# One change to the order of work between the experts and the projections: the filter's products ahead of the gathered rows, its magnitudes among the token groups, the norm's sum directly behind the last group

## The chip, the core and the metric

The kernel runs on one core of a Trainium2 chip, in one launch. The metric is the device time of the launch in microseconds (us). The engines are TensorE (PE, matrix products and transposes), VectorE (DVE), ScalarE (ACT, functions from tables), GpSimd (POOL, here the issuer of gathers) and SyncE (SP, the issuer of most loads). Each works through its own queue in the order of the program and waits on semaphores for the others.

## The reference

Two transformer blocks follow each other on 512 tokens of width 1024. The first has attention, a convolution and a mixture of experts. The second has an attention with a context, a convolution with long implicit filters, and a large product-key memory. What matters here is the end of the first and the beginning of the second:

```python
# end of block one: each token adds the output of two experts
y = y + jnp.einsum('nef,efd->nd', act, w_down[sl])     # per group of experts
x = x + y
# begin of block two: norm over the features, then shift and scale
h = modulate(rmsnorm(x, norm_mix_g), sh1, sc1)
z = h @ w_in                                           # q, k, v, z_hy, gates
# the implicit filters, which need no token; two orders, forward and backward
h = (hmid @ w4).reshape(L, 2, 2, 512) * exp(-t01 * deltas)
k = concatenate([fwd, 0, bwd reversed])
k = k / (sum(abs(k), axis=0) + EPS)
kf = rfft(k, axis=0)
```

q and k of block two are normed per head and rotated.

## The kernel before

Tokens lie on the free axis: X holds the stream as 8 tiles of 128 features by 512 tokens, H the normed stream in the same shape. The experts write their rows to memory (`y_rows`); GpSimd then gathers for each group of 128 tokens two rows per token, eight gathers in all. The fourth group's two wait for the first group's weighing.

The work behind the experts is a list of steps, `ORDER2` (L330 to L336). VectorE, ScalarE and TensorE each go through the same list and do their own share of each step, in the functions `keys` and `filters`. The list is thus the order of three queues at once. Its steps:

- `kv`: keys and values of the context (TensorE).
- `cb q`, q = 0 to 3, a token group: VectorE weighs and sums the two gathered rows (`weigh`, of the next group also), TensorE transposes the sum (8 transposes, two banks), VectorE adds both halves to X, ScalarE squares the group (L1703) into one buffer, and VectorE reduces the squares over the features (`sum_squares`, L969) one group later.
- `xn`: the reduction of the last group, and on TensorE one product with ones that sums over the partitions (L2294).
- `hx`: mean and root (Ln and Exp on ScalarE, `root`), refinement on VectorE (`refine`), the eight operations that write H, and the shift on ScalarE (L1715).
- `k1`, `v1`, `qq 0` to `qq 5`, `ro`: keys, values and four query blocks (L2301, L2308, L2318), each with a norm (product L1988, `mean`, `root`, `head`) and a rotation (product L2324, `rotate`). Step `qq i` has block i, the norm product and root of the block before, and the head gain and the rotation product of the one before that.
- `fc o c`: for filter order o, one chunk of positions: a forward and a backward product of 64 rows (L2339) in banks 4 and 5, each emptied by VectorE with the decay. The bank must be emptied before the next chunk's product.
- `fa o i`: ScalarE takes four magnitudes into two alternating buffers (L1740), TensorE sums each with a product with ones into bank 3 (L2344).
- `fs o`: VectorE forms differences and sums (four operations of L592 and four of L600), adds EPS to the sum of magnitudes, ScalarE inverts it through Ln and Exp (L1744, L1746), VectorE refines it (two operations).
- `ff o f`: the filters' transform, 16 matmuls (L2358), emptied by VectorE.

The order before is, step by step:

```
kv fc00 cb0 fc01 cb1 fc02 cb2 fc03 cb3 fa00 xn fa01 hx fs0 k1 ff00 v1 ff01 qq0 fc10 qq1 fc11
qq2 fc12 qq3 fc13 fa10 qq4 fa11 qq5 fs1 ff10 ro ff11
```

Behind the list TensorE goes straight on with the projections of the long convolution (`hy_part`, L2375).

Of the kernel before, what the change touches and what calls it, by code (L numbers as in the profile page):

```python
# [7 lines left out]
S = 512  # L8
D = 1024
# [65 lines left out]
def program(nc, A, out):  # L75
# [11 lines left out]
    with ctx:  # L87
# [239 lines left out]
        slots.take("f1")  # L327


        ORDER2 = [("kv",), ("fc", 0, 0)]  # L330
        for q in range(4):
            ORDER2 += [("cb", q)] + ([("fc", 0, q + 1)] if q < 3 else [])
        ORDER2 += [("fa", 0, 0), ("xn",), ("fa", 0, 1), ("hx",), ("fs", 0)]
        fl_steps = [("ff", 0, f) for f in range(2)] + [("fc", 1, c) for c in range(4)] + [("fa", 1, 0), ("fa", 1, 1), ("fs", 1)] + [("ff", 1, f) for f in range(2)]
        ORDER2 += interleave([("k1",), ("v1",)] + [("qq", c) for c in range(6)], fl_steps, 1.2)
        ORDER2 += fl_steps[:1] + [("ro",)] + fl_steps[1:]  # L336

        CB_PRE = (2, 4, 8, 12)
        CB_ADD = (6, 10, 14, 16)
# [248 lines left out]
        def vector_program(eng):  # L588
# [412 lines left out]
            def keys(kind, i=0):  # L1001
                if kind == "cb":
                    combine(i)
                if kind == "xn":
                    sum_squares(3)
                if kind == "hx":
                    norm(11, 1.0 / D, S)
                    for k in range(8):
                        stt(H[:, k, :], X[:, k, :], G2[:, k:k + 1], NR, MUL, MUL).then_inc(s["h_v"], 1)
                    mean(12, 1.0 / 64, 256)  # L1010
                if kind == "k1":
                    head(12, KK[:, 512:768], 256, par("kg2", 0))
                if kind == "v1":
                    mean(13, 1.0 / 64, 512)
                if kind == "qq":
                    if i >= 2:
                        if i == 2:
                            dve.wait_ge(s["rope"], 48)
                        rotate(i - 2, QQ[:, i - 3, :] if i > 2 else KK[:, 0:512])
                    if i == 0:  # L1020
                        head(13, KK[:, 0:512], 512, par("kg2", 0))
                    if i >= 2:
                        head(12 + i, QQ[:, i - 2, :], 512, par("qg2", 0))
                    if 1 <= i < 5:
                        mean(13 + i, 1.0 / 64, 512)
                if kind == "ro":
                    rotate(4, QQ[:, 3, :])

            def filters(kind, o, i=0):
                at = 24 * o  # L1030
                if kind == "fc":
                    fw, bw = SB_[:, i, :], DB_[:, i, :]
                    dec = k4(slot["f2"][:, 0:2048])
                    dve.wait_ge(*full["f2"])
                    dve.wait_ge(s["md_mm"], 2 * NP)
                    dve.wait_ge(s["fl_mm"], at + 2 * i + 1)
                    fl_inc(tt(fw, bank[4], dec[:, i, :], MUL), ("bf", o, i))
                    dve.wait_ge(s["fl_mm"], at + 2 * i + 2)
                    fl_inc(tt(bw, bank[5], dec[:, i, :], MUL), ("bb", o, i))
                    if i == 0:  # L1040
                        dve.wait_ge(s["fl_v"], fl[0])
                        fl_inc(v.memset(bw[0:1, :], 0.0), ("td", o, 0))
                    else:
                        mark["td", o, i] = fl[0]
                if kind == "fs":
                    dve.wait_ge(s["fl_a"], 10 * o + 8)
                    for c in range(4):
                        fl_inc(tt(DB_[:, c, :], SB_[:, c, :], DB_[:, c, :], SUB))
                    dve.wait_ge(s["fl_v"], fl[0])
                    for c in range(4):  # L1050
                        fl_inc(stt(SB_[:, c, :], SB_[:, c, :], 2.0, DB_[:, c, :], MUL, SUB), ("sd", o))
                    dve.wait_ge(s["fl_mm"], at + 16)
                    fl_inc(ts(ft[1], bank[3], EPS, None, ADD), ("abs", o))
                    dve.wait_ge(s["fl_a"], 10 * o + 10)
                    fl_inc(stt(ft[1], ft[1], -1.0, FI, MUL, MUL))
                    dve.wait_ge(s["fl_v"], fl[0])
                    fl_inc(stt(FI, ft[1], 2.0, FI, ADD, MUL), ("inv", o))
                if kind == "ff":
                    kc, ks = KF[:, 8 * o + 2 * i:8 * o + 2 * i + 2, :], KF[:, 8 * o + 4 + 2 * i:8 * o + 6 + 2 * i, :]
                    even, odd, n = ft[0], FI2, at + 16 + 4 * i  # L1060
                    dve.wait_ge(s["cb_v"], 16)
                    dve.wait_ge(s["rope"], 48)
                    dve.wait_ge(s["fl_v"], mark["inv", o])
                    for x, (name, dst) in enumerate((("cos", kc), ("sin", ks))):
                        dve.wait_ge(s["fl_v"], fl[0])
                        dve.wait_ge(s["fl_mm"], n + 2 * x + 1)
                        fl_inc(tt(even, bank[4], FI, MUL), (name, "even", o, i))
                        dve.wait_ge(s["fl_mm"], n + 2 * x + 2)
                        fl_inc(tt(odd, bank[5], FI, MUL), (name, "odd", o, i))
                        if x == 0:  # L1070
                            dve.wait_ge(s["fl_v"], mark[name, "even", o, i])
                            fl_inc(tt(even, even, SKB[:, o * 512:(o + 1) * 512], ADD))
                        dve.wait_ge(s["fl_v"], fl[0])
                        fl_inc(tt(dst[:, 0, :], even, odd, ADD))
                        fl_inc(tt(dst[:, 1, :], *((odd, even) if x else (even, odd)), SUB))
                    mark["kf"] = fl[0]

            for kind, *i in ORDER2:
                if kind in ("fc", "fa", "fs", "ff"):
                    filters(kind, *i)  # L1080
                else:
                    keys(kind, *i)
# [396 lines left out]
        def scalar_program(eng):  # L1479
# [218 lines left out]
            def keys(kind, i=0):  # L1698
                if kind == "cb":
                    act.wait_ge(s["cb_v"], CB_ADD[i])  # L1700
                    act.wait_ge(s["nmm"], NOFF[11])
                    act.wait_ge(s["ph_v"], PV2 + i)
                    a.activation(TMP[:, 0:2 * S].rearrange("p (k n) -> p k n", k=8), X[:, :, i * 128:(i + 1) * 128], ACT.Square).then_inc(s["ph_a"], 1)  # L1703
                if kind == "hx":
                    root(11, S)
                    act.wait_ge(s["cb_v"], 16)
                    act.wait_ge(s["kv_mm"], 1)
                    a.activation(KK[:, 512:768], bank[0][:, 0:256], ACT.Copy).then_inc(s["kk_a"], 1)
                    act.wait_ge(s["kv_mm"], 2)
                    a.activation(VV[:, 4:6, :], bank[1][:, 0:256].rearrange("p (k n) -> p k n", n=128), ACT.Copy).then_inc(s["kk_a"], 1)  # L1710
                    act.wait_ge(s["nsq"], NOFF[12])
                    squares(12, [KK[:, 512:768]], 256, lambda i: (s["kk_a"], 1))
                    for k in range(8):
                        act.wait_ge(s["h_v"], 25 + k)
                        a.activation(H[:, k, :], H[:, k, :], ACT.Identity, bias=MOD[:, k, 0:1]).then_inc(s["hm_a"], 1)  # L1715
                    root(12, 256)
# [16 lines left out]
            def filters(kind, o, i=0):  # L1733
                if kind == "fa":
                    nn = 4 * i
                    for c in (2 * i, 2 * i + 1):
                        for x in (SB_, DB_):
                            act.wait_ge(s["fl_v"], mark["td", o, c])
                            act.wait_ge(s["fl_mm"], 24 * o + 8 + nn - 1 if nn >= 2 else 24 * o)
                            a.activation((ft[0], FI2)[nn % 2], x[:, c, :], ACT.Abs).then_inc(s["fl_a"], 1)  # L1740
                            nn += 1
                if kind == "fs":
                    act.wait_ge(s["fl_v"], mark["abs", o])
                    a.activation(FI, ft[1], ACT.Ln).then_inc(s["fl_a"], 1)  # L1744
                    act.wait_ge(s["fl_a"], 10 * o + 9)
                    a.activation(FI, FI, ACT.Exp, scale=-1.0).then_inc(s["fl_a"], 1)  # L1746

            for kind, *i in ORDER2:
                if kind in ("fc", "fa", "fs", "ff"):
                    filters(kind, *i)  # L1750
                else:
                    keys(kind, *i)
# [226 lines left out]
        def tensor_program(eng):  # L1979
# [379 lines left out]
                            ins.then_inc(s["fl_mm"], 1)  # L2359

            for kind, *i in ORDER2:
                if kind in ("fc", "fa", "fs", "ff"):
                    filters(kind, *i)
                else:
                    keys(kind, *i)
# [612 lines left out]
```

## Time and profile before

| | |
|---|---|
| median of 3 runs | 2714.17 us (2713.97 to 2717.03) |
| the profiled execution's own time | 2714.08 us |
| its span | 2712.3 us |
| TensorE busy | 2480.9 us, 91% |
| VectorE busy | 1712.5 us, 63% |
| ScalarE busy | 1044.2 us, 38% |
| GpSimd busy | 403.0 us, 15% |

The time is that of the whole launch, and the span that of its instructions. The shares are means over stages with different limits; the steps of the list above lie between about 807 and 978 us. In a timeline an operation's own time is shown; where two follow each other on one engine, the next starts a little before the shown end of the first. The end of a matmul is modelled.

### The profile page before, as it was taken

To read this page: it belongs to the slowest core of one execution; us is meant where nothing else is said; L and a number is where in the kernel's file an instruction comes from. 1 tells how busy PE (TensorE), PEld (TensorE's weight loads), DVE (VectorE), ACT (ScalarE), POOL (GpSimd) and SP (SyncE) were. 2 spreads that over 40 slices of the span, in tenths; PEclk is the share of its full clock that TensorE was granted. 3 is DMA by queue.
4 is the path that set the end of the run, shared out by engine and by line. 5 is a ranking of instruction groups with operands and counts; after the bars stand their busy time and mean duration, and the time that the engine had idled before them with its cause. 6 is when DMAs were issued, how large, how long until landed. Compare 5 with 4: busy or idle time off the path is not lost.

```text
span 2712.3 us, 31160 instructions
## 1 busy us (share of the span) xinstructions
PE 2480.9 (91%) x12293; PEld 1883.7 (69%) x12293; DVE 1712.5 (63%) x2974; ACT 1044.2 (38%) x1307; POOL 403.0 (15%) x299
## 2 busy tenths in 40 slices
PE   6998999587877989999989999989999999999996
PEld 4665676433333434577768999989999988777775
DVE  4524235412116556665642998889999478888886
ACT  4844532220104321377332433436555333333333
POOL 0100000000001000000000011232343134444430
PEclk9999999698986999999999999999999999999998
DMA  4443442499992100211122367769989799999992
GB/s 196 172 162 124 162 179 95 155 383 424 426 383 99 62 31 1 93 63 39 56 93 93 131 216 239 251 233 326 340 347 344 285 383 363 380 381 380 383 369 93
DMA packets 159215, 605.96 MB, mean 223 GB/s; under 512 B 13687, under 2 KB 79351, under 8 KB 126360
## 3 DMA queue, kind: packets, MB, share of 16 engines
q1 hardware_dynamic: 91104, 384.32, 37.8%
q0 software_dynamic: 42480, 154.68, 15.3%
q10 hardware_dynamic: 25480, 64.90, 6.1%
q8 instruction: 99, 1.62, 0.2%
q14 instruction: 52, 0.43, 0.0%
HBM read 533.08 MB, written 70.78 MB: 223 GB/s over the span
## 4 chain that ended last, share of the span: by engine, by line
PE 51%; DVE 21%; DMA 13%; issue 10%; ACT 4%; POOL 1%; ACTq 0%; SPq 0%; DVEq 0%; POOLq 0%
DVE window L592 6%; PE P L2544 4%; PE P L2545 4%; PE P L2546 4%; PE P L2200 4%; DVE part L592 3%; DMA ug<-in_v,sparse 3%; PE P L2375 3%; DVE ug L1375 3%; DMA H<-in_w_up 3%; PE P L2003 2%; DMA vg<-in_v,sparse 2%; PE P L2004 2%; PE P L2005 2%; DVE tmp L600 2%
## 5 line engine op out<-in xcount | busy, mean ns | idle before, releaser
L592 DVE TENSOR_TENSOR part<-raw,part 128x2048 fp32r<-128x2048 f32 x136 | 311.2, 2289 | 166.3 <-ACT part L1858 166.2
L2544 PE MATMUL P<-hr,part 128*128 128x384 f32 (+1 forms) x1136 | 397.8, 350 | 17.8 <-DVE part L592 17.1
L2546 PE MATMUL P<-hr,part 128*128 128x384 f32 (+1 forms) x1136 | 392.3, 345 | 0.0
L2545 PE MATMUL P<-hr,part 128*128 128x384 f32 (+1 forms) x1136 | 392.2, 345 | 0.0
L2663 POOL DMA_INDIRECT ug<-in_ur,sparse x128 | 177.5, 1387 | 1216.1 <-DVE window L1267 754.3
L2648 PE MATMUL P<-part,ge 128*128 128x512 f32 x768 | 301.8, 393 | 10.5 <-DVE part L592 9.8
L1858 ACT ACTIVATE part<-raw 128x2048 fp32r<-128x2048 f32 x136 | 260.5, 1915 | 101.7 <-PE P L2650 82.3
L2649 PE MATMUL P<-part,ge 128*128 128x512 f32 x768 | 299.1, 389 | 0.0
L2650 PE MATMUL P<-part,ge 128*128 128x512 f32 x768 | 298.9, 389 | 0.0
L2544 PEld LDWEIGHTS P<-hr,part 128*128 128x128 f32 x1136 | 215.3, 189 | 28.8 <-DVE part L592 22.9
L2545 PEld LDWEIGHTS P<-hr,part 128*128 128x128 f32 x1136 | 215.2, 189 | 4.8
L2546 PEld LDWEIGHTS P<-hr,part 128*128 128x128 f32 x1136 | 214.9, 189 | 4.9
L592 DVE TENSOR_TENSOR arena<-arena,P 128x512 f32<-128x512 f32 (+3 forms) x100 | 56.8, 577 | 207.6 <-ACT arena L1634 135.4
L2648 PEld LDWEIGHTS P<-part,ge 128*128 128x128 f32 x768 | 144.1, 188 | 49.0 <-DVE part L592 18.7
L1930 ACT ACTIVATE gt<-P 128x384 f32<-128x384 f32 x128 | 62.9, 492 | 296.8 <-PE P L2546 296.6
L1944 ACT ACTIVATE ge<-gin 128x384 fp32r<-128x384 f32 x128 | 65.5, 526 | 262.0 <-DVE gin L592 261.5
L2650 PEld LDWEIGHTS P<-part,ge 128*128 128x128 f32 x768 | 144.2, 188 | 30.2
L2649 PEld LDWEIGHTS P<-part,ge 128*128 128x128 f32 x768 | 144.2, 188 | 29.2
L1375 DVE SCALAR_TENSOR_TENSOR ug<-ug,ht 128x1024 f32<-128x1024 f32 x128 | 154.9, 1218 | 6.9 <-DMA ug<-in_ur,sparse 6.8
L2200 PE MATMUL P<-W,arena 128*64 128x512 f32 x384 | 124.8, 635 | 16.6 <-DMA H<-in_w_up 10.5
L592 DVE TENSOR_TENSOR window<-window 128x1024 bf16<-128x1024 bf16 (+6 forms) x198 | 118.4, 648 | 1.5
L2663 POOL DMA_INDIRECT vg<-in_v,sparse x64 | 101.6, 1588 | 116.0 <-DVE tmp L600 102.4
(359 smaller groups left out, 4483.7 us busy)
## 6 DMA issues: line engine op xcount, KB each, us to landing
raw<-in_u SPq DMA_DIRECT2D x64, 1024.0 KB, 5.3
raw<-in_vd SPq DMA_DIRECT2D x64, 1024.0 KB, 8.0
W<-in_w_up SPq DMA_DIRECT2D x24, 2048.0 KB, 18.3
W<-in_w_in SPq DMA_DIRECT2D x18, 2048.0 KB, 8.5
W<-in_ada_w SPq DMA_DIRECT2D x12, 2048.0 KB, 7.8
a_scratch<-gt ACTq DMA_DIRECT2D x128, 192.0 KB, 3.9
w_scratch<-window ACTq DMA_DIRECT2D x12, 2048.0 KB, 13.1
wr<-w_scratch SPq DMA_DIRECT2D x32, 768.0 KB, 13.4
```

The lines of the kernel that those rows point to most:

```text
L592: return v.tensor_tensor(out=out_, in0=in0, in1=in1, op=op)
L1375: v.scalar_tensor_tensor(out=UG[k % 4], in0=UG[k % 4], scalar=1.0, in1=HT0, op0=MUL, op1=MUL, accum_out=DOT[:, k:k + 1]).then_inc(s["ud_v" ...
L1858: a.activation(PART[n % 2][0], RAW[n % 2], ACT.Copy).then_inc(s["un_hi"], 1)
L2200: ins = t.matmul(bank[2 + i % 2][xs, :], XT[i % 2][:, k, xs], w[:, k, :], start=k == 0, stop=k == 7)
L2375: ins = t.matmul(bank[n % 2], w[:, k, (n % 4) * 128:(n % 4) * 128 + 128], H[:, k, :], start=k == 0, stop=k == 7)
L2544: t.matmul(b, wh[:, k, js], HR[0][:, k, lo:S], start=k == 0, stop=False)
L2545: t.matmul(b, wh[:, k, js], HR[1][:, k, lo:S], start=False, stop=False)
L2546: ins = t.matmul(b, wl[:, k, js], HR[0][:, k, lo:S], start=False, stop=k == 7)
L2648: t.matmul(b, gh[:, k, qs], wh[:, k, :], start=n == 0 and k == 0, stop=False)
L2649: t.matmul(b, gh[:, k, qs], wl[:, k, :], start=False, stop=False)
L2650: ins = t.matmul(b, gl[:, k, qs], wh[:, k, :], start=False, stop=n == 31 and k == 3)
L2663: return g.indirect_dma_start(out=dst, out_offset=None, in_=src, in_offset=bass.IndirectOffsetOnAxis(ap=idx, axis=0)).then_inc(sem_, 16)
```

## The change

The list is written out anew, and three of its steps are cut differently:

```
kv fc00 fc01 fc02 fc03 cb0 fa00 cb1 fa01 cb2 fl0 cb3 xn fd0 hx fi0 k1 v1 ff00 ff01 qq0 fc10 fc11
qq1 fc12 fc13 fa10 qq2 fa11 fl1 fd1 qq3 fi1 qq4 ff10 qq5 ro ff11
```

`fs` becomes three steps: `fl` (EPS on VectorE, then Ln and Exp on ScalarE), `fd` (the eight differences and sums) and `fi` (the two operations of the refinement). The mean of the norm moves from `hx` to `xn` on VectorE, the root from `hx` to `xn` on ScalarE. No instruction, load or gather is added or removed.

```diff
-        ORDER2 = [("kv",), ("fc", 0, 0)]
-        for q in range(4):
-            ORDER2 += [("cb", q)] + ([("fc", 0, q + 1)] if q < 3 else [])
-        ORDER2 += [("fa", 0, 0), ("xn",), ("fa", 0, 1), ("hx",), ("fs", 0)]
-        fl_steps = [("ff", 0, f) for f in range(2)] + [("fc", 1, c) for c in range(4)] + [("fa", 1, 0), ("fa", 1, 1), ("fs", 1)] + [("ff", 1, f) for f in range(2)]
-        ORDER2 += interleave([("k1",), ("v1",)] + [("qq", c) for c in range(6)], fl_steps, 1.2)
-        ORDER2 += fl_steps[:1] + [("ro",)] + fl_steps[1:]
+        ORDER2 = [("kv",)] + [("fc", 0, c) for c in range(4)]
+        ORDER2 += [("cb", 0), ("fa", 0, 0), ("cb", 1), ("fa", 0, 1), ("cb", 2), ("fl", 0), ("cb", 3), ("xn",), ("fd", 0), ("hx",), ("fi", 0)]
+        ORDER2 += [("k1",), ("v1",), ("ff", 0, 0), ("ff", 0, 1), ("qq", 0), ("fc", 1, 0), ("fc", 1, 1), ("qq", 1), ("fc", 1, 2), ("fc", 1, 3)]
+        ORDER2 += [("fa", 1, 0), ("qq", 2), ("fa", 1, 1), ("fl", 1), ("fd", 1), ("qq", 3), ("fi", 1), ("qq", 4), ("ff", 1, 0), ("qq", 5), ("ro",), ("ff", 1, 1)]
...
                 if kind == "xn":
                     sum_squares(3)
+                    mean(11, 1.0 / D, S)
                 if kind == "hx":
-                    norm(11, 1.0 / D, S)
+                    refine(11, S)
...
-                if kind == "fs":
+                if kind == "fl":
+                    dve.wait_ge(s["fl_mm"], at + 16)
+                    fl_inc(ts(ft[1], bank[3], EPS, None, ADD), ("abs", o))
+                if kind == "fd":
                     dve.wait_ge(s["fl_a"], 10 * o + 8)
                     for c in range(4):
                         fl_inc(tt(DB_[:, c, :], SB_[:, c, :], DB_[:, c, :], SUB))
                     dve.wait_ge(s["fl_v"], fl[0])
                     for c in range(4):
                         fl_inc(stt(SB_[:, c, :], SB_[:, c, :], 2.0, DB_[:, c, :], MUL, SUB), ("sd", o))
-                    dve.wait_ge(s["fl_mm"], at + 16)
-                    fl_inc(ts(ft[1], bank[3], EPS, None, ADD), ("abs", o))
+                if kind == "fi":
                     dve.wait_ge(s["fl_a"], 10 * o + 10)
...
+                if kind == "xn":
+                    root(11, S)
                 if kind == "hx":
-                    root(11, S)
...
-                if kind == "fs":
+                if kind == "fl":
                     act.wait_ge(s["fl_v"], mark["abs", o])
```

## Rows read from the trace of the kernel before

**Rows 1.** Windows of all engines, busy time by engine; the first line names the columns

```profile
core 0: us, PE busy (x) PEld busy (x) DVE busy (x) ACT busy (x) POOL busy (x), PEclk, DMA share, GB/s
...
825.20:852.40 27.20, 20.24 (x46) 10.61 (x47) 23.80 (x26) 5.27 (x6) 2.60 (x2) 0.50 0.26 91
852.40:866.00 13.60, 9.61 (x19) 3.43 (x17) 2.72 (x4) 8.56 (x13) 0.00 (x0) 0.88 0.00 1
866.00:978.00 112.00, 99.32 (x262) 44.60 (x263) 75.28 (x119) 46.53 (x59) 0.00 (x0) 0.96 0.10 38
978.00:1107.00 129.00, 127.84 (x321) 58.65 (x320) 74.13 (x96) 15.63 (x27) 0.00 (x0) 1.00 0.05 17
```

**Rows 2.** The chain that ended last, whole execution: start us, us, what

```profile
850.92 5.83 PE P L2344 x8
...
866.08 5.39 DVE H L600 x8
...
888.39 7.14 PE P L2308 x64
...
933.62 6.87 PE P L2318 x16
...
977.72 34.35 PE P L2375 x80
```

**Rows 3.** Timeline of TensorE: start us, us, line, operation, count, idle before

```profile
818.11 1.95 PE L2339 MATMUL P<-arena 64*128 64x512 f32 x4 [1.13 <-issue]
...
829.38 3.78 PE L2339 MATMUL P<-arena 64*128 64x512 f32 x4
...
867.74 9.37 PE L2301 MATMUL P<-H,W 128*128 128x512 f32 x16 [1.97 <-ACT H L1715]
...
943.19 1.13 PE L2344 MATMUL P<-ft,cst 128*128 128x512 f32 x2
...
960.30 12.53 PE L2358 MATMUL P<-arena,W 128*128 128x512 f32 x24 [3.02 <-DVE arena L600]
```

**Rows 4.** Timeline of VectorE: start us, us, line, operation, count, idle before

```profile
825.29 0.75 DVE L596 TENSOR_SCALAR arena<-arena 128x1024 f32<-128x1024 f32 x1 [3.86 <-DMA arena<-y_rows,arena]
...
826.08 1.28 DVE L600 SCALAR_TENSOR_TENSOR arena<-arena 128x1024 f32<-128x1024 f32 x1
...
833.20 0.69 DVE L592 TENSOR_TENSOR arena<-P,W 128x512 f32<-128x512 f32 x1 [1.01 <-PE P L2339]
...
835.79 1.28 DVE L592 TENSOR_TENSOR X<-X,P 128x512 f32<-128x512 f32 x2
...
850.38 1.91 DVE L969 TENSOR_REDUCE tmp<-tmp 128x128 f32<-128x1024 f32 x1 [1.18 <-ACT tmp L1703]
...
871.72 2.49 DVE L592 TENSOR_TENSOR arena<-arena 128x512 f32<-128x512 f32 x4
...
946.54 1.42 DVE L600 SCALAR_TENSOR_TENSOR tmp<-tmp 128x512 f32<-128x512 f32 x2
```

**Rows 5.** Windows of TensorE alone: busy us (instructions), granted clock, DMA share, GB/s

```profile
821.00:822.00 1.00, 0.00 (x0) 0.55 0.97 410
...
829.00:846.00 17.00, 17.00 (x39) 0.50 0.21 63
...
855.00:856.00 1.00, 1.00 (x3) 0.88 0.00 0
...
961.00:962.00 1.00, 1.00 (x2) 0.52 0.00 0
```

**Rows 6.** Timeline of ScalarE: start us, us, line, operation, count, idle before

```profile
849.29 1.06 ACT L1703 ACTIVATE tmp<-X 128x1024 f32<-128x1024 f32 x1 [3.11 <-DVE tmp L969]
...
850.25 0.61 ACT L1740 ACTIVATE ft<-arena 128x512 f32<-128x512 f32 x1
...
861.95 1.28 ACT L1494 ACT_TABLE_LOAD   x1
```

More of the change, by code:

```diff
@@ L1078, in vector_program @@
             for kind, *i in ORDER2:
-                if kind in ("fc", "fa", "fs", "ff"):
+                if kind in ("fc", "fa", "fl", "fd", "fi", "ff"):
                     filters(kind, *i)
@@ L1748, in scalar_program @@
             for kind, *i in ORDER2:
-                if kind in ("fc", "fa", "fs", "ff"):
+                if kind in ("fc", "fa", "fl", "fd", "fi", "ff"):
                     filters(kind, *i)
@@ L2361, in tensor_program @@
             for kind, *i in ORDER2:
-                if kind in ("fc", "fa", "fs", "ff"):
+                if kind in ("fc", "fa", "fl", "fd", "fi", "ff"):
                     filters(kind, *i)
```

## The prediction

> **What bounds the kernel now.** I read the page first, then windows of the stretch between the experts and the projections, then the chain, then the queues of TensorE, VectorE and ScalarE there. The reader is to see that this stretch, 818 to 978 us, is the only one touched, and that it has no single bound. From 825.2 to 852.4 VectorE is busy 23.8 of 27.2 us: the token groups [rows 1]. From 852.4 to 866.0 nobody is: TensorE 9.6 of 13.6, VectorE 2.7. From 866 to 978 TensorE has 99.3 of 112.0, and from 978 to 1107 it has 127.8 of 129.0 [rows 1]. The chain enters that last stretch at 977.72 through TensorE's queue [rows 2]; the next weight loads wait for products there, not for a time of day. So whatever moves 977.72 moves the end, one to one. I count the shift of 977.72.
>
> Two moments measure it: the first H operation, 866.08 [rows 2], and 977.72. Between them lie 111.6 us.
>
> **The filter's products ahead of the rows.** Products fc 0,0 to 0,3 are four chunks. One chunk (4 matmuls with 64 rows) takes 1.95 us at the full clock, 3.78 at half [rows 3]. The first starts at 818.11 as before. VectorE must empty both banks before the rows' first multiply, which is behind them in its queue; before, it started as the gather landed, at 825.29 [rows 4]. The last chunk's start to VectorE's next operation is 2.6 us at full clock and 4.4 at half (829.38 to 833.81, where the multiply before followed the evacuation starting 833.20) [rows 3, 4]. All at the full clock: chunks start at 818.1, 820.05, 821.95, 823.9, multiply at 826.5. But the clock drops to half at about 821.5 [rows 5], after 1.95 us of such products and a pause. I take half from there: chunks at 820.05, 822.3 (the drop falls into the one before), 826.05, multiply at 830.5. I choose it because in 829 to 846 TensorE was busy 17.00 of 17.00 us with just these products and transposes, and was granted 0.50 throughout [rows 5]. Call the start W: 830.5, bound 826.5.
>
> By the Trainium skill ("TensorE: Matmul & The Clock Gate", "What's actually happening") the clock goes by how busy the engine is, and activity releases the throttle. Taken literally W would be 826.5, since TensorE would be busy from 818 on; the row of 17.00 busy us at 0.50 is against it.
>
> **Magnitudes among the groups.** In every queue the order is cb0, fa, cb1, fa, cb2, fl, cb3. A group is on VectorE: weigh 2.0 (0.75 and 1.28), two additions 1.2, reduction 1.8 to the next operation (1.91 as shown) [rows 4]; ScalarE squares it in 1.06 and takes a magnitude in 0.61 [rows 6]. Four magnitudes feed four ones-products. TensorE's matmuls stay in order, so the transposes of the next group now stand behind them. From W:
> - weigh 0 to 2.0, weigh 1 to 4.0, additions 0 to 5.2, square 0 to 6.3, first magnitude to 6.9, first ones-product at 7.0.
> - four ones-products: 5.83 us in the chain before, from 850.92, the clock rising under way at about 855.1 [rows 2, 5]. All at full they are 3.7 (943.19, 0.93 each with their waits) [rows 3], all at half 7.5 (twice). I take 5.83, as TensorE again comes from a pause. Transposes 1 then start at 12.8, half of them done 13.3.
> - VectorE was done with weigh 2 at 7.2: it stands 6.1 us before additions 1. Queued behind them are reduction 0, weigh 3 and all else. Additions 1 to 14.6, reduction 0 to 16.4, weigh 3 to 18.3.
> - square 1 must wait for reduction 0, as both use one buffer: 16.5 to 17.5. Magnitudes, products 18.1 to 23.9, additions 2 from 24.4 to 25.6: another 6.1 us stand. Reduction 1 to 27.4.
> - fl: 0.6 on VectorE, additions 3 to 29.2, reduction 2 to 31.0. ScalarE after square 2 (28.6) has load 1.28, Ln, load 1.28, Exp: to 32.4, so square 3 comes 1.3 us later than reduction 2 lets it. Reduction 3 ends at 35.4.
> Before, the same distance was 825.29 to 852.3, 27.0 us [rows 4]. Six evacuations of 0.6 have left it, 12.2 us of standing and the 1.3 have entered it. With both rounds at full clock it is 31.3, with both at half 38.8.
>
> Each table load there shows as 1.28 us, with the Exp 0.01 us behind it [rows 6]. The Trainium skill ("ScalarE: Activation LUTs", "What ACT_TABLE_LOAD costs") gives 2.66 us for a switch, drain and load. By that, fl's two switches would put square 3 another 2.8 us later; the rows show the load alone, so the sum has none of it.
>
> **The norm.** The sum's product goes straight behind reduction 3; before it queued behind four ones-products (5.83), and ScalarE's Ln behind the last magnitude, so the distance to H was 866.08 - 852.3 = 13.8 us [rows 2]. Now: product and hand-over 2.0 at half clock (1.0 at full), mean 0.6, then fd's eight operations 4.85 (four take 2.49 [rows 4]) stand ahead of the refinement on VectorE; ScalarE's Ln, load, Exp (2.6) hide behind them. Refinement 2.2 (0.71 each [rows 4]). Sum 9.6. This saves 4.2 us; without fd in between it would save 6.4.
>
> First H operation: 830.5 + 35.4 + 9.6 = 875.5, 9.4 later than before.
>
> **From H to the projections.** Before: k1's 9.37 us [rows 3], and TensorE open 12.7 us in all [rows 1], 3.0 of it ahead of 960.30, where it waited for the filter's eight operations on VectorE, and most of the rest behind its first inversion; after that pause the clock fell, and 24 matmuls took 12.53 us instead of 10.3, which is three times the 6.87 of 16 halved [rows 2, 3, 5]. The new order removes most: fd, fi are done before k1 ends. Counted from H: k1 1.7 to 11.0; the norm's product now stands straight behind k1, copy and square 1.3 open; v1 7.1, ff 0,0 and 0,1 6.9 each, query block 0 6.9 (rows of 7.14 and 6.87 [rows 2]), two chunks 3.9: 44.8; norm, block 1, rotation 8.6; two chunks and four ones-products 7.6: 61.0; norm, block 2 7.8; then magnitudes stand behind block 2's copy and square on ScalarE (0.6 and 0.63 [rows 6]), 1.9 after block 2, so the last ones-products run 70.8 to 74.5. So far this is 3.2 us open.
>
> Now the new wait. From F = 74.5: VectorE has fl, fd (5.5), rotation 1 (1.9), head 15 (2.8: refinement 2.1, gain 0.7), mean 16, to 10.9. TensorE has norm 16, block 3 to 7.8, and must wait for head 15 at 10.3 to rotate: 2.5 open. ScalarE's root 16 needs mean 16 and stands ahead of block 3's copy and square, so norm 17 starts at 14.7: 3.5 open. VectorE has fi (1.4), rotation 2, head 16 to 17.0: rotation product there, 1.4 open. ff 1,0 takes 6.9. VectorE empties it 2.1 later, and only then has rotation 3 and head 17 (4.8), for which the product in front of ff 1,1 waits: 7.0 open. At full clock all through ff 1,1 ends at F + 39.5. After 2.6 us of work in 10, and again after 7 us of nothing, I expect half clock as after 957: 2.2 us on ff 1,0, 0.9 and 0.9 on single products, 1.2 on the last. F + 44.8, against 25.4 with no wait (the products alone). H to projections 119.3 against 111.6: 7.7 later.
>
> **Sum.** 9.4 + 7.7 = 17.1 us. The profiled execution took 2714.08 us with a span of 2712.3; the median of the runs is 2714.17, the same. 2714.1 + 17.1 = 2731.2. The added loads, gathers and transfers are none; the fourth group's gather is issued when weigh 0 is done, 8 to 11 us before weigh 3, which starts at W + 16.4, so it stays covered.
>
> **Rivals.** A change of 0.2% (5.4 us) is about what a measurement of this kernel can tell from none.
> - *The clock holds.* If the products and hand-overs keep 2.4 GHz: W 826.5, groups 31.3, norm 8.6, H at 866.4, end 866.4 + 74.5 + 39.5 = 980.4. That is +2.7: 2716.8, no change. For it: only 3.0 us of pause precede the fall at 961, so falls depend on little. Against: the same, since pauses of 4 and 7 us are worse. 0.10.
> - *The transposes are not held.* If groups run on while ones-products wait, 12.2 us go: 17.1 - 12.2 = 4.9, 2719.0, no change. Against: TensorE's order in all rows is the program's. 0.04.
> - *The tail is TensorE's alone (faster).* If VectorE's and ScalarE's work after the last magnitudes hides behind block 3 and ff 1,0, H to projections is 74.5 + 25.4 = 99.9, 11.7 less than before. It decides when H comes less than 6.3 us late; with W = 826.5 it comes 5.4 late: -6.3 and 2707.8. For it: most of TensorE's open time before, 12.7 us, is really removed. Against: the three queues as written. With W = 830.5 it gives -2.3, no change. 0.08.
>
> **How the numbers follow.** The forecast, slower by 17 us, has 0.78, the held clock 0.10, the transposes 0.04, the tail 0.08. Slower is 0.78 and 0.01 of the two that end at no change, whose own sizes may be off: 0.79; the same 0.13; faster 0.08. Its own range is 2722 to 2735: W at 826.5 takes 4.0 off, rounds at full clock 4.1, a full-clock tail 5.3, rounds at half add 3.4. For 8 in 10 the range reaches down to the held clock: 2716 to 2736.
>
> **What would show it.** Right: the rows' first multiply at 830 rather than 825; two idle spells of about 6 us on VectorE put down to TensorE's transposes, before the second and third additions; first H operation near 875; no ones-product between reduction 3 and the norm's product; an idle spell of some 7 us on TensorE ahead of the last rotation's product. Wrong: H at or before 866, or a TensorE without gaps from the last magnitudes to the projections; either takes about half of the sum away.

## The result, and the profile after

The changed kernel took 2731.36 us (median of 4, 2728.33 to 2733.16) against 2714.61 for the kernel before beside it. The ratio over all runs is 1.0053, with a 95% interval of 1.0036 to 1.0071 (the two medians alone divide to 1.0062): slower by about half a per cent, 14 us, with 10 to 19 in the interval. The profiled execution took 2731.46 us, its span is 2729.7, 17.4 more than before. Its instructions are the same 31160.

The changed kernel's line numbers differ by a few from those before: its transposes are L2183, its filter products L2340, its ones-products L2345. In windows of all engines (columns as in [rows 1]) the stretches after are these; the borders are the rows' first multiply, the end of the last reduction, the first H operation and the start of the projections:

```profile
831.10:866.70 35.60, 16.78 (x48) 8.55 (x48) 20.73 (x22) 13.82 (x17) 2.22 (x2) 0.69 0.10 30
866.70:876.50 9.80, 3.30 (x4) 1.00 (x4) 7.54 (x12) 3.39 (x6) 0.00 (x0) 0.50 0.00 0
876.50:993.90 117.40, 100.19 (x261) 45.08 (x262) 69.69 (x109) 42.93 (x55) 0.00 (x0) 0.92 0.10 36
993.90:1123.00 129.10, 127.94 (x321) 58.74 (x320) 74.43 (x97) 15.62 (x27) 0.00 (x0) 1.00 0.05 17
```

The groups' stretch has grown from 27 to 35.6 us, and VectorE works in it for fewer us than before. The norm's stretch has shrunk from 13.6 to 9.8. The stretch from H to the projections has grown from 112 to 117.4 while TensorE's work in it stayed about 100. Behind it nothing changed: 127.94 of 129.1 against 127.84 of 129.0.

VectorE's timeline after, in the groups and the norm (compare [rows 4]):

```profile
830.54 0.69 DVE L589 TENSOR_TENSOR arena<-P,W 128x512 f32<-128x512 f32 x1 [1.01 <-PE P L2340]
831.15 0.74 DVE L593 TENSOR_SCALAR arena<-arena 128x1024 f32<-128x1024 f32 x1
...
843.77 1.28 DVE L589 TENSOR_TENSOR X<-X,P 128x512 f32<-128x512 f32 x2 [5.40 <-PE P L2183]
...
855.72 1.28 DVE L589 TENSOR_TENSOR X<-X,P 128x512 f32<-128x512 f32 x2 [6.90 <-PE P L2183]
...
864.82 1.87 DVE L966 TENSOR_REDUCE tmp<-tmp 128x128 f32<-128x1024 f32 x1 [2.42 <-ACT tmp L1703]
...
869.46 2.49 DVE L589 TENSOR_TENSOR arena<-arena 128x512 f32<-128x512 f32 x4
...
876.57 5.39 DVE L597 SCALAR_TENSOR_TENSOR H<-X,mods,tmp 128x512 f32<-128x512 f32 x8
```

The first multiply follows the last emptying at 831.15 and no longer the gather. The two idle spells, 5.40 and 6.90 us, end with TensorE's transposes (L2183); the last reduction waits 2.42 for the fourth square.

TensorE's timeline after (compare [rows 3]):

```profile
818.21 12.29 PE L2340 MATMUL P<-arena 64*128 64x512 f32 x16 [1.52 <-issue]
833.36 1.94 PE L2183 MATMUL P<-cst,arena 128*128 128x128 f32 x8 [2.86 <-DVE arena L597]
838.05 2.07 PE L2345 MATMUL P<-ft,cst 128*128 128x512 f32 x2 [2.75 <-ACT ft L1741]
...
843.14 1.04 PE L2183 MATMUL P<-cst,arena 128*128 128x128 f32 x8
848.57 2.07 PE L2345 MATMUL P<-ft,cst 128*128 128x512 f32 x2 [4.39 <-ACT ft L1741]
...
878.23 8.93 PE L2302 MATMUL P<-H,W 128*128 128x512 f32 x16 [3.95 <-ACT H L1716]
888.50 1.12 PE L1989 MATMUL P<-tmp,cst 128*128 128x512 f32 x2 [1.35 <-ACT tmp L1488]
889.47 7.31 PE L2309 MATMUL P<-W,H 128*128 128x128 f32 x64
...
951.20 1.02 PE L1989 MATMUL P<-tmp,cst 128*128 128x512 f32 x2
...
961.85 1.12 PE L2325 MATMUL P<-arena,cst 128*128 128x512 f32 x2 [2.76 <-DVE arena L597]
966.20 2.08 PE L1989 MATMUL P<-tmp,cst 128*128 128x512 f32 x2 [3.23 <-ACT tmp L1488]
968.54 2.07 PE L2325 MATMUL P<-arena,cst 128*128 128x512 f32 x2 [0.27 <-DVE arena L597]
970.40 7.16 PE L2359 MATMUL P<-arena,W 128*128 128x512 f32 x16
984.44 2.08 PE L2325 MATMUL P<-arena,cst 128*128 128x512 f32 x2 [6.87 <-DVE arena L597]
986.30 7.74 PE L2359 MATMUL P<-arena,W 128*128 128x512 f32 x16
```

Read the transposes at 843.14: they stand directly behind the ones-products that began at 838.05, which themselves waited for ScalarE's magnitude. In the late part the waits are 2.76, 3.23, 0.27 and 6.87 us.

The clock granted to TensorE (windows of TensorE alone, columns as in [rows 5]) fell in the middle of the filter's products, at about 820.5 us, while they kept it busy:

```profile
819.00:820.00 1.00, 1.00 (x3) 1.00 1.21 512
820.00:821.00 1.00, 1.00 (x3) 0.73 0.87 365
...
829.00:830.00 1.00, 1.00 (x2) 0.50 0.07 29
```

In the chain after, the norm's product follows the last reduction with nothing between, and the root is covered by the eight differences (compare [rows 2]):

```profile
864.82 1.88 DVE tmp L966
...
866.75 2.09 PE P L2295 x2
...
868.86 0.69 DVE tmp L594
869.55 2.41 DVE arena L589 x4
...
871.99 2.50 DVE arena L597 x4
874.48 0.61 DVE tmp L589
```

### The profile page after: what moved, and what is told of

It is laid out like the page before. It is cut to its first block, busy times and chain, and to the rows that moved or that the text cites. A ratio compares the mean times of both kernels' runs of the same rounds, so it can differ in the third digit from the quotient of the medians.

```text
span 2729.7 us, 31160 instructions
## 1 busy us (share of the span) xinstructions
PE 2482.2 (91%) x12293; PEld 1884.8 (69%) x12293; DVE 1712.3 (63%) x2974; ACT 1043.8 (38%) x1307; POOL 406.7 (15%) x299
## 4 chain that ended last, share of the span: by engine, by line
PE 52%; DVE 21%; issue 11%; DMA 9%; ACT 4%; POOL 2%; ACTq 0%; DVEq 0%; SPq 0%; POOLq 0%
DVE window L589 6%; PE P L2545 4%; PE P L2547 4%; PE P L2546 4%; PE P L2201 3%; DVE part L589 3%; PE P L2376 3%; DVE ug L1375 3%; DMA vg<-in_v,sparse 3%; DMA H<-in_w_up 2%; PE P L2004 2%; DVE tmp L597 2%; PE P L2005 2%; PE P L2006 2%; PE P L2232 1%
## 5 line engine op out<-in xcount | busy, mean ns | idle before, releaser
L2649 PE MATMUL P<-part,ge 128*128 128x512 f32 x768 | 301.8, 393 | 12.2 <-DVE part L589 11.4
L589 DVE TENSOR_TENSOR arena<-arena,P 128x512 f32<-128x512 f32 (+3 forms) x100 | 56.7, 576 | 207.6 <-ACT arena L1634 135.5
## 6 DMA issues: line engine op xcount, KB each, us to landing
w_scratch<-window ACTq DMA_DIRECT2D x12, 2048.0 KB, 12.7
```

What stands on the lines that cost most here:

```text
L589: return v.tensor_tensor(out=out_, in0=in0, in1=in1, op=op)
L2649: t.matmul(b, gh[:, k, qs], wh[:, k, :], start=n == 0 and k == 0, stop=False)
```

## The experiments

The experts end a few us earlier or later in each execution. So all traces are compared by their distance from the experts' end (the start of VectorE's last copy out of the experts, 806.93 before, 806.26 after), in us:

| kernel | rows' first multiply | last reduction ends | first H operation | projections start | against before |
|---|---|---|---|---|---|
| before | 18.4 | 45.4 | 59.2 | 170.6 | |
| changed | 24.9 | 60.4 | 70.3 | 187.6 | +17.0 |
| changed, again | 22.9 | 58.0 | 67.9 | 187.4 | +16.8 |
| products ahead alone | 20.9 | 42.3 | 55.9 | 167.4 | -3.3 |
| the same, again | 21.0 | 42.4 | 56.0 | 167.5 | -3.2 |
| front alone | 21.7 | 56.7 | 66.6 | 176.9 | +6.3 |
| late order alone | 18.7 | 45.6 | 59.2 | 182.3 | +11.7 |
| magnitudes behind keys | 20.1 | 41.4 | 49.1 | 175.3 | +4.7 |
| kept warm | 21.0 | 56.7 | 66.6 | 181.3 | +10.7 |
| gains first | 22.9 | 58.0 | 65.7 | 183.2 | +12.6 |
| everything out of the front | 18.6 | 45.5 | 53.2 | 176.6 | +6.0 |
| sum straight, then magnitudes | 21.1 | 42.4 | 50.1 | 165.2 | -5.4 |
| the same, kept warm | 20.6 | 42.0 | 49.6 | 166.0 | -4.6 |

Executions of one kernel lay within about 0.3% of its median here, so times carry intervals, and a step is read from the trace. The kernel before has one trace. Its parts come again in other runs: its way to H in the late order alone (59.2), its way from H to the projections in the products ahead alone (111.5 both times). A trace shows one execution, though, and the last column and the timed ratios do not always agree: the changed kernel's 17.0 and 16.8 stand beside ratios that give 14 us (10 to 19) and 12 us (8 to 16).

**The products ahead alone.**

```
 (order before, mean and root in hx as before)
-kv fc00 cb0 fc01 cb1 fc02 cb2 fc03 cb3 fa00 xn ...
+kv fc00 fc01 fc02 fc03 cb0 cb1 cb2 cb3 fa00 xn ...
```

> The kernel before with only the four chunks of filter products moved ahead of the token groups. My theory: the rows' first multiply starts at about 831 as in the changed kernel (5.9 us later than before), but the groups are then free of six evacuations and last 23.4 us instead of 27.0, so the first H operation comes about 2.2 us later than before (868.3), and the projections start 2 us later (980): about 2716.5 us, no change that can be measured. Rival: the 5.9 us are lost whole, since the groups are bound by the chain over TensorE and not by VectorE; then H is at 872 and the time 2720.

Measured: 2712.45 us, ratio 0.9988 (0.9976 to 1.0001). The multiply comes 2.6 us later than before, the groups take 21.4 us instead of 27.0. The six emptyings of 0.6 are 3.6 of these 5.6; most of the rest is VectorE's waiting for products at half clock between the groups (0.57 and 1.01 in the rows around 833.20 before) and 0.29 for a gather. Both theories had the multiply at 831, and it was at 826:

```profile
817.00:826.00 9.00, 8.33 (x22) 1.00 1.00 404
826.00:828.00 2.00, 0.00 (x0) 0.50 0.23 90
828.00:846.00 18.00, 7.79 (x33) 0.50 0.20 58
```

These windows of TensorE alone (columns as in [rows 5]) show the clock at full all through the products, and falling only behind them. My value for the multiply was not general. H came 3.3 us earlier than before where I expected it 2.2 later.

**The front alone.** The changed kernel up to `fi0`, then the order of before.

```
-k1 v1 ff00 ff01 qq0 fc10 fc11 qq1 fc12 fc13 fa10 qq2 fa11 fl1 fd1 qq3 fi1 qq4 ff10 qq5 ro ff11
+k1 ff00 v1 ff01 qq0 fc10 qq1 fc11 qq2 fc12 qq3 fc13 fa10 qq4 fa11 qq5 fd1 fl1 fi1 ff10 ro ff11
```

> The changed kernel up to the first keys, and from there the order of before (filter work spread between the query blocks). My theory: first H operation at 876.6 as in the changed kernel (10.5 us later than before); behind it the 3.3 us in which TensorE waited for the filter's inversion are gone, since the magnitudes are summed early, so H to the projections takes 108.3 us instead of 111.6; projections at 985, 7 us later than before: 2721. Rival: the late part's waits have nothing to do with the order of its steps and are brought by the front; then the projections start at 994 as in the changed kernel: 2731.

Measured: 2721.33 us, ratio 1.0022 (1.0010 to 1.0034). The two spells of VectorE are there again; those of TensorE ahead of the last rotation are not. The distance from H to the projections is 110.4 us. That is 2 more than I expected, and far from the 117 that the rival needs. H came 7.4 us later than before, not 10.5, as the clock did not fall in the products. Beside the products ahead alone this run shows the price of the magnitudes among the groups: from the multiply to the last reduction's end 35.1 us against 21.4.

**The late order alone.** The order of before up to `hx`, its norm as before, then the late order of the change.

```
-k1 ff00 v1 ff01 qq0 fc10 qq1 fc11 qq2 fc12 qq3 fc13 fa10 qq4 fa11 qq5 fd1 fl1 fi1 ff10 ro ff11
+k1 v1 ff00 ff01 qq0 fc10 fc11 qq1 fc12 fc13 fa10 qq2 fa11 fl1 fd1 qq3 fi1 qq4 ff10 qq5 ro ff11
```

> The kernel before up to H (also its norm as before), and from the first keys the order of the changed kernel. My theory: H at 866.1, and from there 117.5 us as in the changed kernel, with TensorE idle some 3, 3 and 7 us ahead of the last three rotations' products: projections at 983.6, 5.9 us later than before: 2720. Rival: the waits come from the front; then 108 to 112 us, projections by 978 and no change, 2714.

Measured: 2727.89 us, ratio 1.0038 (1.0025 to 1.0050), 123.1 us from H to the projections. The waits are those of the changed kernel. The timeline of TensorE:

```profile
882.17 1.18 PE L1985 MATMUL P<-tmp,cst 128*128 128x512 f32 x2 [4.27 <-ACT tmp L1485]
883.14 8.92 PE L2305 MATMUL P<-W,H 128*128 128x128 f32 x64
...
957.15 1.12 PE L2321 MATMUL P<-arena,cst 128*128 128x512 f32 x2 [2.77 <-DVE arena L595]
961.50 2.07 PE L1985 MATMUL P<-tmp,cst 128*128 128x512 f32 x2 [3.23 <-ACT tmp L1485]
979.28 2.07 PE L2321 MATMUL P<-arena,cst 128*128 128x512 f32 x2 [6.88 <-DVE arena L595]
981.15 9.20 PE L2355 MATMUL P<-arena,W 128*128 128x512 f32 x16
```

It cost 11.7 where I expected 5.9. The two first lines say where 4.5 of the difference are: the filter's Ln and Exp stand on ScalarE ahead of the keys' copy when the inversion is not done early, so TensorE waits 4.27 instead of 1.35 for the norm's product, and the values behind it take 8.92 instead of 7.31 at a fallen clock. Most of the rest is the last transform block, 9.20 instead of 7.74. Front and late order each alone add up to 18.0, together they cost 17.0. That the two are so near is partly chance: with both, the early inversion saves these 4.5 us, and in the first trace of the changed kernel H is 3.7 us later than with the front alone, from a clock that fell in the products.

**The magnitudes behind the keys.**

```
-fc03 cb0 fa00 cb1 fa01 cb2 fl0 cb3 xn fd0 hx fi0 k1 v1
+fc03 cb0 cb1 cb2 cb3 xn hx k1 fa00 fa01 fl0 fd0 fi0 v1
```

> The changed kernel with one part of the front undone: the eight magnitudes and their sums stand behind the first keys (k1) and not among the token groups; products ahead, the norm's sum straight behind the last group and the late order stay. My theory: the transposes are no longer held, the groups last 23.4 us from 831.2 instead of 35.5, and nothing stands between the norm's mean and its refinement, so H is at about 862, 14.5 us earlier than in the changed kernel; the eight products with ones now cost TensorE about 8 us behind k1, so the projections start at about 988: 2725, 6 us faster than the changed kernel and still slower than before. Rival: the groups are slow because of the half clock and not because of the order; then they still last about 32 us and the time is 2733 or more.

Measured: 2723.53 us, ratio 1.0027 (1.0017 to 1.0038). The clock in the groups is still half:

```profile
839.30 1.94 PE L2181 MATMUL P<-cst,arena 128*128 128x128 f32 x8 [3.05 <-DVE X L587]
```

Yet they take 21.3 us, not 32 or more: it is the order that made them slow. From the last reduction to H it is 7.7 us. The price of the magnitudes behind the keys is 8.9 us from H to the projections against the changed kernel's first trace, and 6.7 against its second. H was 21.2 us earlier than in the changed kernel and the projections 12.3, where I expected 14.5 and 6: the clock had held through the products, and groups alone take 21.3 us and not 23.4.

**The changed kernel again.**

> The changed kernel as it is, timed and traced once more beside the others. It asks whether the clock falls in the filter's products each time: in the traces of the runs on the products alone, the front alone and the magnitudes behind the keys it stayed at full there and the rows' first multiply came at 826, not 831. If the fall goes with the pause between the context's values and the first filter product (1.5 us in the changed kernel's trace, none in those), a trace without that pause has the multiply at about 826, the projections at about 989 and the time 2726; one with it 994 and 2731.

Measured: 2729.10 us, ratio 1.0044 (1.0029 to 1.0059). The second trace had the multiply 22.9 us behind the experts, not 24.9, with TensorE in these windows:

```profile
807.00:811.00 4.00, 2.30 (x7) 0.79 0.41 160
811.00:814.00 3.00, 2.42 (x6) 0.50 0.94 203
814.00:819.00 5.00, 5.00 (x33) 0.78 1.03 406
819.00:828.00 9.00, 8.59 (x24) 1.00 0.86 349
```

and behind H

```profile
874.92 10.14 PE L2302 MATMUL P<-H,W 128*128 128x512 f32 x16 [3.95 <-ACT H L1716]
```

Here the clock fell ahead of the products, in the context's keys, and was back up for them. No pause preceded the first product, and the clock held through them: so far the expectation. But the multiply came 2 us earlier and not 5, and the projections not at all (992.8, and 2731.8 us for this execution, where 989 and 2726 were expected). The products began 2.5 us later, behind context keys at half clock; behind H the first keys took 10.14 us instead of 8.93; and the late part took 1.0 us more. In these two traces the step is at one place or the other, and the total stays within 0.2 us.

**Kept warm.**

```diff
+            def keep(n):
+                pe.wait_ge(s["fl_v"], mark["abs", 1])
+                for _ in range(n):
+                    t.matmul(bank[3], ones, CST[:, 0:512], start=True, stop=True)
```

called with 2 ahead of the rotation in qq 3, 3 ahead of the norm in qq 4, 7 ahead of the rotation in qq 5.

> The changed kernel, and in TensorE's three late idle spells idle products that nobody reads (2, 3 and 7 pairs of matmuls, about 0.86 us a pair at full clock), ahead of the third rotation's product, the fifth norm's and the last rotation's. My theory: the late stretch pays some 4 us for the half clock (single products of 2.08 instead of 0.95, the last transform block 7.5 instead of 6.9); with the clock held, from the last magnitudes' sum to the projections takes 38 to 39.5 us instead of 42.7, 3 to 4 us less in all. Rival: the waits are set by VectorE and ScalarE alone and the clock is no part of them; then 42.7 stays, or grows by products that come in the way.

Measured: 2728.72 us, ratio 1.0047 (1.0030 to 1.0064), beside 1.0044 for the changed kernel: not told apart. In the trace (TensorE's timeline) the late part did shorten:

```profile
943.95 1.02 PE L1989 MATMUL P<-tmp,cst 128*128 128x512 f32 x2
...
958.96 1.12 PE L1989 MATMUL P<-tmp,cst 128*128 128x512 f32 x2 [0.65 <-ACT tmp L1488]
961.30 1.12 PE L2334 MATMUL P<-arena,cst 128*128 128x512 f32 x2 [1.22 <-DVE arena L597]
962.26 7.03 PE L2368 MATMUL P<-arena,W 128*128 128x512 f32 x16
969.12 6.17 PE L2273 MATMUL P<-cst 128*128 128x512 f32 x14
976.17 1.12 PE L2334 MATMUL P<-arena,cst 128*128 128x512 f32 x2 [0.87 <-DVE arena L597]
```

From the norm behind the last magnitudes to the projections it is 40.1 us instead of 42.7 (43.7 in the changed kernel's second trace). So in this trace the half clock was worth 2.6 to 3.6 us there, and the rest of the stretch is the waits' own. The timed runs do not confirm a gain, though the projections start 6 us sooner than in the changed kernel's traces: the profiled execution took 2725.67 us, 3 less than the median of its kernel.

**The gains first.**

```
-xn fd0 hx fi0 ... qq4 ff10 qq5 ro ff11
+xn hx fd0 fi0 ... qq4 qq5 ro ff10 ff11
```

> The changed kernel with two steps of its list put elsewhere: the filter's differences (fd 0) behind the norm (hx) instead of ahead of it, and the last query step and rotation (qq 5, ro) ahead of both late transform blocks instead of between them. My theory: from the last reduction to the first H operation takes 7.3 us instead of 9.9 (after that nothing is late, as keys cover the differences); and with the last rotation's gain ahead of the transform blocks TensorE waits for it some 5 us there, but no longer 6.9 us between the blocks, so from the last magnitudes' sum to the projections takes about 40 us instead of 42.7. Together 4 to 6 us less than the changed kernel. Rival: the differences are hidden by ScalarE's root anyway and the wait for the gain is the same wherever it stands; then no difference.

Measured: 2726.17 us, ratio 1.0033 (1.0020 to 1.0046), on the chip where the changed kernel had 1.0044. The intervals of the two overlap, so the gain is read from the trace alone. The first half came as expected: 7.7 us from the last reduction to H instead of 9.9. The second did not: 42.3 us from the norm to the projections instead of 42.7. TensorE now waits 4.95 for the last gain, but at a fallen clock, and the two transform blocks behind it take 16.2 us, where 32 such matmuls took 14.2 earlier in the changed kernel.

**Everything out of the front.**

```
+kv fc00 cb0 fc01 cb1 fc02 cb2 fc03 cb3 xn hx k1 fa00 v1 fa01 fl0 fd0 qq0 fi0 ff00 qq1 ff01 fc10 qq2 fc11 fc12 qq3 fc13 fa10 qq4 fa11 qq5 fl1 fd1 fi1 ff10 ro ff11
```

> A new list that takes what the runs speak for: the filter's chunks between the groups as before, nothing but the groups until the last reduction, the norm straight behind it, then keys, magnitudes behind the first keys and behind the values, transforms one at a time between the query blocks, and the late order close to that of before. My theory: H comes some 6 us earlier than before (distance from the last reduction 7.5 instead of 13.8 us), and from H to the projections about 106 us instead of 111.6: 12 us less than before, 2702. Rival: what is taken out of the front must be paid behind it, as TensorE has the same products to do; then H comes earlier, but the projections within 3 us of before, 2711 to 2714.

Measured: 2719.27 us, ratio 1.0005 (0.9995 to 1.0016). In the trace H came 6.0 us earlier as expected, but the projections 6.0 later than before, while the timed ratio allows 4 us at most and gives 1; which of the two stands for the kernel is open. Either way the 12 us of gain are not there, and the rival was nearer. My count was wrong: the 111.6 us of before do not hold the eight ones-products of the first filter, which lie ahead of H there; behind it they cost TensorE about 7.5 us (eight of 0.93). The magnitudes there bring waits of their own (1.87 and 1.20), and the last filter's differences had lost some of their cover (a wait of 4.87 where before had 3.02).

**The sum straight, then the magnitudes.**

```
+kv fc00 fc01 fc02 fc03 cb0 cb1 cb2 cb3 xn fa00 fa01 hx fd0 k1 fl0 fi0 v1 ff00 ff01 qq0 fc10 qq1 fc11 qq2 fc12 qq3 fc13 fa10 qq4 fa11 qq5 fd1 fl1 fi1 ff10 ro ff11
```

> Products ahead as in the changed kernel, the groups alone, the norm's sum and root straight behind the last reduction, and only then the eight magnitudes with their sums, so that they lie under the refinement and the writing of H; differences behind H, inversion under k1, then values before transforms, and the late order of before. My theory: from the last reduction the first H operation takes 7.5 us, k1 starts at about 14 with the clock up, and the 3.3 us ahead of the first transform block are gone, so the projections start some 4 us earlier than with the products ahead alone, 7 to 8 less than before: a ratio of about 0.997. Rival: the magnitudes then hold up the shift on ScalarE, which feeds k1; then k1 starts no earlier and the time is that of the products ahead alone, 0.999.

Measured: 2710.94 us, ratio 0.9979 (0.9967 to 0.9990), faster than the kernel before and the changed one. Against the products ahead alone (0.9986 beside it) the times do not tell it apart. The trace has the projections 5.4 us earlier than before and 2.2 earlier than the products alone; I had expected 4 there. H comes 5.9 us earlier than with the products alone, and H to the projections takes 3.7 longer, since the ones-products now stand ahead of the keys. TensorE's timeline shows the fill: the ones-products begin 6 us behind the norm's product, while H is being made.

```profile
847.56 2.08 PE L2293 MATMUL P<-tmp,cst 128*128 128x512 f32 x2 [6.48 <-DVE tmp L964]
853.55 2.07 PE L2343 MATMUL P<-ft,cst 128*128 128x512 f32 x2 [3.91 <-ACT ft L1739]
```

**The same, kept warm.** Three pairs of the unread products ahead of `ff10`.

> The kernel of the run on the sum straight and then the magnitudes, with three pairs of unread products in TensorE's wait ahead of the last order's transforms. My theory: the clock no longer falls there (24 matmuls in 10.3 us and not 12.5), 2 us less. Rival: no difference, as the fall is not caused by that wait.

Measured: 2714.47 us, ratio 0.9989 (0.9977 to 1.0000), the projections at 166.0 instead of 165.2. It tells little: in this trace and in the one without the added products the clock fell earlier, among the last ones-products, and was back for the transforms. There was no fall left to prevent, and the added products began only when the sums were read, so that they delayed the transforms themselves.

**The products ahead, again.**

> The products ahead alone once more, beside the two above. Its first ratio was 0.9988 (0.9976 to 1.0001), and its trace had the rows' first multiply 0.7 us behind the gather's usual landing, the clock at full through the products. If that holds, 0.999 again and a multiply at about 826; where the clock falls in the products, the multiply is at 831 and the ratio 1.000 to 1.001.

Measured: 2713.66 us, ratio 0.9986 (0.9974 to 0.9998). The multiply was at 21.0 us behind the experts with the clock at full, as in the first trace. The two runs agree that this part of the change is a small gain, 3 to 4 us; only the second interval leaves out 1.

## Why the prediction was right, and which of its steps missed

- *The size.* 17.1 us was forecast; the trace has 17.0 to the projections and 17.4 in the span. By parts: H late by 10.5 against 9.4 forecast (11.2 counted from the experts' end), H to projections longer by 5.8 (117.3 us) against 7.7. The match to 0.1 us is therefore partly luck: the front came out 1.8 too long and the rest 1.9 too short, and in the second trace the split is another (8.8 and 8.0) with the same total. The timed ratios, 14 and 12 us, lie below the sum. What the prediction had right is the direction, the order of size and the two mechanisms that carry it, the held transposes and the late waits.
- *The products ahead of the rows.* W was 831.15 (forecast 830.5). In this execution the clock fell at 820.5 and the products ran at half. But that was this execution's, and so luck: in the changed kernel's second trace and in the eight others with the products ahead the clock was at full there and the multiply 20.1 to 22.9 us behind the experts instead of 24.9. I took the row of 17.00 busy us at 0.50 for a sign that such products would not hold the clock; it shows only that, once it was down, products and transposes did not raise it. This step of mine was right in number and wrong as a rule, and the held clock, my first rival, was true for this one term. Alone, the products ahead even gain 3 us, where my terms give a loss of 2.
- *The magnitudes among the groups.* From the multiply to the last reduction's end 35.5 us (forecast 35.4), spells of 5.4 and 6.9 against 6.1 and 6.1 (in the chain the four ones-products take 5.25 us in the first round and 6.68 in the second, as the clock rises sooner in the first; 5.83 was forecast for each, and the two misses cancel), and 1.2 us of lateness of the fourth square as worked out. The runs without magnitudes among the groups have 21.3 to 21.4 us: 14 us are the price, against 12.2, 1.3 and fl's 0.6 forecast. The forecast's step-by-step count holds, as it leaves 21.3 for the groups without the spells. Its bridge from the kernel before does not: 27.0 less 3.6 plus 12.2 and 1.3 is 36.9 and not 35.4, because before also lost about 2 us to waits at half clock and for a gather. This is the cause that the experiments show most plainly.
- *The norm.* 9.9 us against 9.6. The run with the differences behind H has 7.7, so they stood on the path, for 2.2 us.
- *The late order.* To the last magnitudes' sum 74.6 us from H (74.5 forecast), then 42.7 (44.8 forecast). The waits 2.76, 3.23, 0.27, 6.87 stand for 2.5, 3.5, 1.4, 7.0: the third was short because the product ahead of it ran at half clock. The half clock on the transform blocks was mis-sized: 0.3 and 0.7 us, not 2.2 and 1.2, since the clock came back just as they began. The run kept warm puts all of it at 2.6 to 3.6 us; I had 5.3. One reading of the kernel before was wrong and did no harm to the sum: of its 12.7 open us only 3.27 stand behind the first inversion, not most of what is left beside the 3.0 ahead of 960.30; another 2.60, 1.19 and 0.87 are in the late part.
- *The rivals.* The transposes are held, as the runs without magnitudes in the groups show. The tail is not TensorE's alone: with the late order and nothing else the waits are all there. The clock held through the products in nine traces of ten, but not through the rest.
- *The half clock and the Trainium skill.* The Trainium skill ("TensorE: Matmul & The Clock Gate", "What's actually happening") lets activity release the throttle. By that rule W was to be 826.5. Nine of the ten traces with the products ahead agree with it in the clock through the products (1.00 in 817 to 826 above). The tenth, the changed kernel's first, does not: there the clock fell to 0.50 while the products kept TensorE busy. Nor do the 17 busy us at 0.50 before [rows 5].

## What to carry to other kernels

Before a step is put between two others of an in-order queue, follow it through every queue: a product that waits for another engine holds all behind it, and here the chain addition, square, magnitude, product, transpose, addition grew in a place where one engine had been the bound. Fill an engine's gap with work whose inputs are already there (the products ahead, the magnitudes under the writing of H), not with work that depends on what the bound engine is just making. A chain of small dependent operations (rotation, gain, mean, root) wants long products between its links. Whether its last link had better stand ahead of the last long block is open: with the gains first the late part took 42.3 us instead of 42.7.

## What the runs showed of the hardware that was not expected

One and the same busy work went with either level of TensorE's clock. The products of 64 rows ran at 1.00 to their end, 7.8 us, in nine of ten traces. In the tenth, the changed kernel's first, they began at 1.00 behind a pause of 1.52 us, the clock fell at 820.5, and it stayed at 0.50 for the 10 us that the products still took, with TensorE busy throughout. Mixed with transposes they stayed at 0.50 for 17 us before [rows 5]. So such products did not raise a clock that was down, and did not always keep one that was up. In the nine traces the clock had fallen and come back in the context's keys and values just ahead, and no pause followed; in the tenth it had been at 1.00 there. Which of the two decides, the pause or the earlier fall, these runs do not show.

The place of the fall differs between executions of one kernel (in the products at 820.5 in one trace, in the context's keys at about 809 in the next), with a distance to the projections that differs by 0.2 us.
